# A narrower first group of w_in, fewer blocks before the second piece of x, and a staggered load of its tiles

## The diff under test

The first group of w_in is columns 2304 to 2815 (q and ga) in place of 1920 to 2815 (gp, q and ga); gp becomes a group of its own, the second of four. The slab by slab part thus has four blocks in place of seven. In pass 1, q and ga follow, then gp of both passes. All four pairs of transposes of pass 1 but the first now come behind the last slab, in a row; the first stands before it, where before there were two, before the last two slabs. Tiles 1, 2 and 3 of the rows of pass 1 are asked for when slabs 0, 2 and 4 of the first group have landed.

```diff
-SLABS = [(1920, DIN), (1152, 1920), (0, 1152)]
+SLABS = [(2304, DIN), (1920, 2304), (1152, 1920), (0, 1152)]
...
-FIRST = ["gp0", "gp1", "gp2", "q0", "q1", "ga0", "ga1"]
+FIRST = ["q0", "q1", "ga0", "ga1"]
...
-    order = [("params",), ("T", 0), ("first",), ("t", 1, 2), ("t", 1, 3)]
-    order += blocks("gp", 3, 1) + blocks("q", 2, 1)
-    order += blocks("ga", 2, 1) + [("foldT",), ...
+    order = [("params",), ("T", 0), ("first",), ("t", 1, 1), ("t", 1, 2), ("t", 1, 3)]
+    order += blocks("q", 2, 1) + blocks("ga", 2, 1)
+    order += blocks("gp", 3, 0) + blocks("gp", 3, 1) + [("foldT",), ...
...
             take(("t", 1, 0), 2)
-            at[0] = (at[0] + 7) % 8
-            take(("t", 1, 1), 2)
...
-                    if kb >= KB - 2:
-                        transposes(1, kb - (KB - 2))
+                    if kb == KB - 1:
+                        transposes(1, 0)
...
+                    if name == "gp0" and c == 0:
+                        e.wait_ge(s_win[1][kb], 16)
...
             for c in range(2):
-                for j in range(3):
-                    gate("gp%d" % j, c)
                 for p in range(2):
                     query(c, p)
                 gate("ga0", c)
                 gate("ga1", c)
+            for c in range(2):
+                for j in range(3):
+                    gate("gp%d" % j, c)
...
             def load_second_x():
                 for i in range(4):
+                    if i > 0:
+                        e.wait_ge(s_win[0][2 * i - 2], 16)
                     e.dma_start(out=xr[i][:], in_=rows(x_d, 4 + i)).then_inc(s_xb[i], 16)
```

More of the change, by code:

```diff
@@ L36, in blocks @@
         return [("in", "%s%d" % (kind, j), c) for j in range(n)]
-    order = [("params",), ("T", 0), ("first",), ("t", 1, 2), ("t", 1, 3)]
-    order += blocks("gp", 3, 1) + blocks("q", 2, 1)
-    order += blocks("ga", 2, 1) + [("foldT",), ("in", "gc0", 0), ("fold",), ("in", "gc1", 0)] + blocks("xp", 3, 0)
+    order = [("params",), ("T", 0), ("first",), ("t", 1, 1), ("t", 1, 2), ("t", 1, 3)]
+    order += blocks("q", 2, 1) + blocks("ga", 2, 1)
+    order += blocks("gp", 3, 0) + blocks("gp", 3, 1) + [("foldT",), ("in", "gc0", 0), ("fold",), ("in", "gc1", 0)] + blocks("xp", 3, 0)
     order += [("in", "gc2", 0), ("in", "gc0", 1), ("in", "gc1", 1), ("mT",), ("in", "xp0", 1), ("in", "gc2", 1)]
@@ L240, in build_nc @@
         s_xr = [sem("xres_loaded%d" % i) for i in range(4)]
-        s_win = [[sem("win_%d_%d" % (n, kb)) for kb in range(KB)] for n in range(3)]
+        s_win = [[sem("win_%d_%d" % (n, kb)) for kb in range(KB)] for n in range(4)]
         s_mem = [sem("mem_loaded%d" % i) for i in range(2)]
@@ L349, in inproj @@
                 for kb in range(KB):
-                    if name == "gp0" and c == 1 and kb % 2 == 0:
+                    if name == "q0" and c == 1 and kb % 2 == 0:
                         read_out(("t", c, kb // 2))
+                    if name == "gp0" and c == 0:
+                        e.wait_ge(s_win[1][kb], 16)
                     if name == "xp0" and c > 1:
@@ L356, in inproj @@
                     if name == "xc0" and c == 0:
-                        e.wait_ge(s_win[2][kb], 16)
+                        e.wait_ge(s_win[3][kb], 16)
                     ins = e.matmul(ps[:, b, :], lhsT=weights(name, kb), rhs=xT[c % 2][:, kb, :],
@@ L366, in fold_transposes @@
                         if g == 0:
-                            e.wait_ge(s_win[1][kb], 16)
+                            e.wait_ge(s_win[2][kb], 16)
                         o = COL["xp"] + 96 * g
@@ L1040, in _ @@
             for n, (a, z) in enumerate(SLABS):
-                if n == 2:
+                if n == 3:
                     e.dma_start(out=E[:], in_=wkv_d.rearrange("(kb p) c -> p kb c", p=128)).then_inc(s_wkv, 16)
@@ L1102, in _ @@
             load_second_x()
-            e.wait_ge(s_win[0][KB - 2], 16)
+            e.wait_ge(s_win[1][KB - 2], 16)
             e.wait_ge(s_hb, 8)
@@ L1106, in _ @@
             e.dma_start(out=xr[3][0:96, 0:384], in_=pscale_d.partition_broadcast(96)).then_inc(s_poolw, 16)
-            e.wait_ge(s_win[1][3], 16)
+            e.wait_ge(s_win[2][3], 16)
             for i in range(2):
                 e.dma_start(out=xr[i][:], in_=rows(mem_d, i)).then_inc(s_mem[i], 16)
-            e.wait_ge(s_win[2][5], 16)
+            e.wait_ge(s_win[3][5], 16)
             load_x(2)
```

## The program it belongs to

```python
def hybrid_layer(x, mem, ...):
    h = rmsnorm(x, pre_w)
    proj = h @ w_in                      # (4096 x 1024) @ (1024 x 2816) for each batch element
    xc, bg, cg, gc, xp, gp, q, ga = jnp.split(proj, splits, axis=-1)
    y_conv = bg * short_conv_causal(cg * xc, conv_w)
    y_pool = multiscale_pool(xp, pool_w, pool_scale)
    y_att = memory_attention(q, rmsnorm(mem, mem_norm_w), w_kv)
    y = jnp.concatenate([y_conv * jax.nn.silu(gc), y_pool * jax.nn.silu(gp),
                         y_att * jax.nn.silu(ga)], axis=-1) @ w_out
    return x + rmsnorm(y, post_w)
```

## Where the time went without the edit

| what | value |
|---|---|
| median of 3 runs | 479.78 us (478.6 to 481.96) |
| profiled execution | 476.96 us, span 475.4 us (cores 473.4 to 475.4) |
| busy share of the span | PE 96%, DVE 70%, ACT 55%, POOL 7% |
| queue q1 (x, residuals, stores) | 56.40 MB in 39.9% of the span of 16 engines (190 us): 297 GB/s while it moves |
| chain that ended last | PE 93%, DMA 4% |

### One profiled run, no edit

How to read it: one execution, slowest core, us unless ns; L and a number is a source line. 1 busy time by engine, 2 the same in 40 slices (tenths; PEclk the granted TensorE clock), 3 DMA queues, 4 the chain that set the end, 5 groups by cost and what they waited for, 6 DMA issues and landing times.

```text
span 475.4 us, 8272 instructions; the slowest of 8 cores (473.4 to 475.4 us)
## 1 busy us (share of the span) xinstructions
PE 456.9 (96%) x2413; PEld 210.4 (44%) x2413; DVE 332.6 (70%) x501; ACT 259.3 (55%) x513; POOL 34.8 (7%) x84
## 2 busy tenths in 40 slices
PE   2799999999999999999999999999999999999994
PEld 2544655444444444444444444444444444444442
DVE  3521388898888389854898468963998558852886
ACT  5544696665643665465554655456643733446343
POOL 4910010010000000000001000000001000000000
PEclk9989999999999999999999999999999999999999
DMA  7999999748118911981248511891139021511124
GB/s 219 228 159 207 164 189 235 223 78 233 45 45 201 320 56 66 201 265 45 90 106 239 187 45 45 168 311 53 71 85 224 21 90 44 153 69 46 44 90 177
DMA packets 44989, 65.86 MB, mean 139 GB/s; under 512 B 27801, under 2 KB 30994, under 8 KB 44946
## 3 DMA queue, kind: packets, MB, share of 16 engines
q1 hardware_dynamic: 39680, 56.40, 39.9%
q0 software_dynamic: 5216, 8.91, 12.3%
q10 hardware_dynamic: 50, 0.01, 0.0%
HBM read 51.16 MB, written 16.78 MB: 143 GB/s over the span
## 4 chain that ended last, share of the span: by engine, by line
PE 93%; DMA 4%; issue 0%; DVE 0%; DVEq 0%; ACT 0%; POOL 0%; ACTq 0%; POOLq 0%
PE ps_all L358 62%; PE ps_all L463 23%; DMA w_in_sb<-w_in 3%; PE ps_all L342 2%; PE ps_all L425 2%; PE ps_all L446 1%; DMA xin<-x 1%; PE ps_all L435 1%; PE ps_all L472 1%; PE ps_all L381 0%; PE ps_all L369 0%; PE ps_all L405 0%; PE ps_all L413 0%; DVE xT L816 0%; PE ps_all L319 0%
## 5 line engine op out<-in xcount | busy, mean ns | idle before, releaser
L358 PE MATMUL ps_all<-xT,w_in_sb 128*128 128x512 bf16 x1352 | 299.2, 379 | 0.2 <-DVE xT L816 0.2
L358 PEld LDWEIGHTS ps_all<-xT,w_in_sb 128*128 128x128 bf16 x1352 | 131.0, 99 | 162.4 <-issue 11.1
L463 PE MATMUL ps_all<-w_out_sb,YT 128*128 128x512 bf16 x496 | 111.5, 379 | 0.0
L924 DVE SCALAR_TENSOR_TENSOR tpost<-ps_all,rstd_y,postw_bc 128x1024 f32<-128x1024 f32 x28 | 35.9, 1282 | 61.9 <-ACT rstd_y L537 61.8
L463 PEld LDWEIGHTS ps_all<-w_out_sb,YT 128*128 128x128 bf16 x496 | 48.5, 98 | 58.5 <-issue 0.2
L529 ACT ACTIVATE junk<-ps_all 128x1024 bf16<-128x1024 f32 (+1 forms) x33 | 32.8, 993 | 59.8 <-PE ps_all L463 59.1
L863 DVE SCALAR_TENSOR_TENSOR sB<-sA,wcol 128x525 f32<-128x525 f32 (+1 forms) x48 | 36.5, 760 | 5.0
L929 DVE TENSOR_TENSOR xr<-tpost,xr 128x1024 f32<-128x1024 f32 x28 | 34.3, 1225 | 7.4 <-DVE tpost L924 5.0
L524 ACT ACTIVATE E<-ps_all 128x512 bf16<-128x512 f32 x64 | 33.1, 613 | 10.0 <-PE ps_all L425 10.0
L529 ACT ACTIVATE junk<-xin 128x1024 bf16<-128x1024 f32 x28 | 29.5, 1054 | 3.7 <-DMA xin<-x 2.4
L606 ACT ACTIVATE ta<-U,pcol 128x512 f32<-128x512 f32 x24 | 16.4, 713 | 26.4 <-DVE U L882 26.4
(11 more groups left out here) (98 smaller groups left out, 360.8 us busy)
## 6 DMA issues: line engine op xcount, KB each, us to landing
xr<-x SPq DMA_DIRECT2D x32, 512.0 KB, 12.1
xin<-x SPq DMA_DIRECT2D x28, 512.0 KB, 8.4
out<-xr SPq DMA_DIRECT2D x28, 512.0 KB, 2.7
w_in_sb<-w_in POOLq DMA_DIRECT2D x8, 288.0 KB, 41.4
w_in_sb<-w_in POOLq DMA_DIRECT2D x8, 224.0 KB, 16.9
w_in_sb<-w_in POOLq DMA_DIRECT2D x8, 192.0 KB, 22.6
out<-xin SPq DMA_DIRECT2D x3, 512.0 KB, 2.6
E<-w_kv POOLq DMA_DIRECT2D x1, 1024.0 KB, 36.2
```

The costliest lines, as they stand in the source:

```text
L358: ins = e.matmul(ps[:, b, :], lhsT=weights(name, kb), rhs=xT[c % 2][:, kb, :], start=(kb == 0), stop=(kb == KB - 1))
L463: ins = e.matmul(ps[:, b + half, :], lhsT=YT[c % 2][:, kb, i * 128:(i + 1) * 128], rhs=w_out_sb[:, kb, half * 512:(half + 1) * 512], start ...
L924: e.scalar_tensor_tensor(out=tpost[:].rearrange("p (a f) -> p a f", a=2), in0=ps[:, b:b + 2, :], scalar=rstd_y[:, i:i + 1], in1=postw_bc[: ...
```

## Forecast, written ahead of the run

TensorE works without a gap from 37 us, so only earlier idle time and slow clock count, at most 5.2 us. 3.3 gained, about 3 lost, about 1 gained of clock: 1.3 us net, 478.5 us (476.0 to 481.0).

## Measured

New time over old: 1.015, so slower.

| what | before | changed |
|---|---|---|
| median, first chip | 481.0 us (478.6 to 481.96, 5 runs) | 488.1 us (487.31 to 488.97, 5 runs) |
| ratio of the times, first chip | | 1.015, 95% interval 1.011 to 1.019 |
| median, second chip | 476.75 us | 482.31 us |
| ratio of the times, second chip | | 1.0124, 95% interval 1.0107 to 1.0141 |
| spans of cores 4 to 7, first chip | 473.7 to 475.4 us | 479.0 to 481.0 us |

The kernel is slower, by 5.6 to 7.1 us. In all five runs of the changed kernel on the first chip, cores 0 to 3 show a lower granted clock (0.971 to 0.984, where cores 4 to 7 have 0.985 to 0.992) and longer spans (483.1 to 487.4 us), so the second chip and the spans of cores 4 to 7 measure the change more cleanly. A ratio is the time over that of the kernel before on the same chip.

What follows compares the result with a forecast made beforehand.

Steps and rivals of the forecast that it cites:

- the arrival of the last tile of the second x: Load of the second x: last tile asked for about 17.5 us, landing 5 us later, scaled at 25 to 26 us.
- the forecast 2.7 us: Behind the last tile's arrival: square sum, scale factor and scaling end 2.7 us later, as in the kernel before.
- The wait sized at 2 to 3 us: TensorE at the transposes of the second x, before the last slab: a new wait of 2 to 3 us.
- The three waits for slabs nearly away: First blocks on TensorE: waits of 0.56, 0.56 and 2.14 us for w_in slabs nearly vanish, about 3 us gained.
- a dip of the clock after the new gap: TensorE after the wait for the second x: a likely clock dip, giving back part of the 1.8 us.
- about 1 us gained of the 1.8 us: Multiplications from 23.29 us, 1.8 us slower than the later pace before: about 1 us of clock gained.
- TensorE reached the transposes: TensorE gets to the transposes of the second x, before the last slab, at about 23 us.
- the gp blocks: They need the second group of w_in only at about 35 us, by when it has landed.
- The rival that was named: Tiles behind slabs 2 and 4 come later, against later groups' traffic; scaled at 29 us, about 482 us; no separate chance.

## Looking back

### Why the prediction was wrong

- **The forecast.** 478.5 us (476.0 to 481.0), about 1.3 us under the kernel before. Measured: 7 us over the kernel before on the first chip (ratio 1.015) and 5.6 us over it on the second (ratio 1.0124). The direction was wrong.

- **The main cause** is the late request of tiles 1 to 3 of the second x, which wait for slabs 0, 2 and 4 of w_in. Put alone into the kernel before, those waits give a ratio of 1.0141; with them taken out of the changed kernel the ratio is 1.0019 (1.0008 to 1.0031). TensorE stands 7.5 us on average over the cores at the transposes of the second x, where it never stood before.

- **The step that failed** was the arrival of the last tile of the second x: "asked for when slab 4 lands, about 17.5 us by my estimate, and comes 5 us later: scaled at 25 to 26 us". On core 7 the tile was asked for at 18.6 us and its square sum began at 27.88 us, 9.3 us later; the chain behind it took the forecast 2.7 us, and VectorE had scaled it at 30.57 us. The wait sized at 2 to 3 us was 7.5. The 5 us had no row under it, while the profile of before had medians of 7.1 us from issue to landing for the four tiles of the first x and 15.5 us for those of the second, all eight asked for in a row. In the changed kernel with all later w_in traffic held back until tile 3 had landed, the tiles still took 7.4 to 8.6 us on the slowest core, so the later groups, which the prediction blamed in its rival, are only a small part. The tiles came behind the rest of the first group itself, and no byte of them moved until 18 us, 2.75 us after tile 1 was asked for.

- **Tile 1 was left out.** Only the last tile was followed. Tile 1 was asked for at 14.78 us and used at 23.75, and the three square sums, which had been spread over the loads, now came in a row, 2 us apart. ScalarE waited only 0.21 us for tile 3 itself, so even an instant tile 3 would have been scaled no sooner than about 30 us. With the later groups held back there was no wait for tile 3 at all, and the last scaling still began at 29.76 us.

- **The slabs: the gain was right, its price was not.** "The three waits for slabs nearly away" was so (3.0 us before, 0.05 after). The prediction gave two reasons, fewer columns in the first group and three tiles put behind it. The runs part them: the narrow group alone waits 2.9 us for slabs, the wide group with the tiles put behind it 1.0 us. So the late request did most of it, and these bytes were paid for at the transposes instead, at 7.5 us for 3.0.

- **The clock: the mechanism right, the sign of the term wrong.** The prediction expected a dip of the clock after the new gap, and still counted about 1 us gained of the 1.8 us that the slow clock had cost before. The granted clock was 0.50 behind the gap (30 to 35 us) as it had been behind the wait for slabs before (24 to 27 us), and it cost 2.55 us: the transposes, the last slab and the other transposes took 1.01, 1.91 and 2.77 us, and with 112 idle multiplications that kept TensorE busy through the wait 0.61, 1.03 and 1.50. In the time of the kernel this is about 1.9 us (ratio 1.0085 in place of 1.0124).

- **The sum, redone** for the start of the transposes of w_in, measured 5.9 us later on the second chip than in the trace of before from the first: 7.5 of new wait, minus 3.0 of slabs, plus 0.8 of clock (2.55 in place of 1.8, both from single cores) is 5.3. The rest is 0.6 us. In the mean of the eight cores the work ahead of the first slab ends 0.2 us later (17.15 us, before 16.95), which is part of it; what is left is not settled.

- **What held.** TensorE reached the transposes at 23.2 us (forecast 23), and the gp blocks never waited for their new group. The rival that was named, the scaled tile ready only at 29 us and about 482 us, has the right path: the tile was ready at 30.6 us. But it counted 2 us of loss where 5.6 to 7 were measured, and it laid the delay to the traffic of the later groups, which has little part in it.

### What to carry to other kernels

Holding back a load to give another one room pays only if the held one has slack, and its slack is to be counted from the landing of the trigger, plus what a request takes under the load of that moment (here 7 to 9 us for 512 KB, where the bytes alone at the 297 GB/s of the x queue would take an estimated 2 us), plus the whole chain of the engines behind it, for the first held piece as for the last. Where the DMA engines are full, as here, an order of requests moves the same bytes about: it is worth changing only if the bytes put back are needed later than those put ahead. Read the time from issue to landing in the profile of the same stretch before pricing a new trigger.

### What the hardware showed unasked

In the changed kernel with the later groups of w_in held back, tile 1 was requested at 15.25 us on a queue with nothing else in it. No byte of that queue moved before 18 us, and the tile was usable at 23.97, although only 1.3 MB of w_in was still to be read by the other queue. The Trainium skill, "DMA: Bandwidth & Descriptors", Queues, rings and completion order, says that an engine takes turns between its queues packet by packet. An estimate from that page and the 270 GB/s that the engines moved from 15.25 to 26 us, with turns of equal size, would give the tile half the rate at once and land it in about 3.9 us; the trace has 8.7 us, and the measurement decides. Why the tile's bytes stand still in the first 2.75 us was not tried.
